# The first six v rows of an expert gather, asked for in turn with the first u rows

## The chip, the cores and the metric

The kernel runs on one core of a Trainium2 chip. The metric is device time in microseconds (us) of one execution; the median of three runs of the kernel before is 3186.94 us (3185.25 to 3187.95). Times in the rows are microseconds from the start of the profiled span, if nothing else is said.

## The reference

Two blocks act on 256 tokens of width 1024, all in float32. The first block has two layers; each is a mixer (differential attention, a short convolution and a gated linear attention, with projections before and after) and then a layer of experts. The second block (gated feed-forward layers, dilated attention, retention) is not touched by the change.

The layer of experts picks for each token, in each of 8 heads, the 16 best of 16384 experts. An expert is one row of `peer_u` and one row of `peer_v`, 1024 numbers each:

```python
ub = jnp.take(u, eb, axis=0)
hb = jax.nn.gelu(jnp.einsum('tkd,td->tk', ub, xb), approximate=False)
vb = jnp.take(v, eb, axis=0)
return jnp.einsum('tk,tkd->td', gb * hb, vb)
```

So each token needs 128 u rows, a dot product with each, a weight from it, and the weighted sum of 128 v rows.

## The kernel before

The first block runs in four stages (two layers by two tiles of 128 tokens). A stage is a mixer and then 128 picks. A pick is one expert for each of 128 tokens: one gather of 128 u rows (one per partition) and one of 128 v rows, 512 of each in all. A "u row" or "v row" below means such a gather of 128 x 1024 numbers. The picks of a stage run while the mixer of the next stage does its projections: every engine has one list of instructions, in which the picks' steps stand in order of the pick's number n, and a table of slots (`DVE_AT`, `ACT_AT`, `PE_AT`, `POOL_AT`, with `BASE`) says behind which n a step of the next mixer stands. The mixer of stage 0 runs before the first pick.

For pick n the engines do this:

- POOL (GpSimd) issues the gathers, `gather_u` (line 3507) and `gather_v` (line 3520), each into a ring of six buffers (`RING`, `urow` and `vrow`). The u row n waits until the dot of row n-6 has been done; the v row n waits until TensorE has used row n-6 (the semaphores `u_rows_used` and `v_rows_used`). In the kernel before, the v row n-18 is asked for behind the u row n (`LAG_V` = 18). The first v row also waits for a store of bias rows (line 3471), since their buffer lies under the v ring.
- VectorE takes the dot product of the u row with the tokens (`dot`, line 2289). After the 16 dots of a head it makes the weights (lines 2297 and 2303). In between it finds the experts of later heads (`route`, lines 2230 to 2281).
- ScalarE puts each weight on a diagonal (line 3143), 19 picks behind.
- TensorE multiplies that diagonal with the v row and sums in PSUM (`weighted_row`, line 1222), 21 picks behind.

The mixer of stage 1 begins among these picks: VectorE squares the tokens behind dot 14 (line 1865), POOL takes the root behind the gathers of n = 20 (line 3430), VectorE scales the tokens behind dot 16 (line 1873), and TensorE turns them behind n = 20 (line 749). The first weighted v row stands behind that, at n = 21, and the projections of stage 1 (line 720) follow from n = 24. Their weights are loaded by SyncE's queue into four buffers (`half`, line 3617), the next one when TensorE has used an earlier one.

Of the kernel before, what the change touches and what calls it, by code (L numbers as in the profile page):

```python
# [49 lines left out]
RING = 6  # L50
# [119 lines left out]
LAG_V, LAG_DIAG, LAG_SUM = 18, 19, 21  # L170
# [71 lines left out]
def program(nc, a, out, scratch, plan):  # L242
    ctx = ExitStack()
    with ctx:
# [3171 lines left out]
        def _(pool):  # L3416
# [84 lines left out]
            def gather_u(n):  # L3501
                u, k = divmod(n, TOPK)
                if k == 0:
                    pool.wait_ge(eid_ready, u + 1)
                if n >= RING:
                    pool.wait_ge(u_used, n - RING + 1)
                G.indirect_dma_start(  # L3507
                    out=urow[:, n % RING, :], out_offset=None, in_=table_u,
                    in_offset=bass.IndirectOffsetOnAxis(ap=eid[:, u % 4, k:k + 1], axis=0)
                ).then_inc(u_ready[n % RING], 16)  # L3510

            def gather_v(n):
                u, k = divmod(n, TOPK)
                if n == 0:
                    pool.wait_ge(toep_stored, 16)
                if n >= RING:
                    pool.wait_ge(v_used, n - RING + 1)
                if n - RING >= SHARED:
                    pool.wait_ge(v_added, n - RING - SHARED + 1)
                G.indirect_dma_start(  # L3520
                    out=vrow[:, n % RING, :], out_offset=None, in_=table_v,
                    in_offset=bass.IndirectOffsetOnAxis(ap=eid[:, u % 4, k:k + 1], axis=0)
                ).then_inc(v_ready[n % RING], 16)

            def first_block():
                mixers = Strewn(stage, early, POOL_AT)
                mixers.upto(-1)
                for n in range(STAGES * PICKS):
                    gather_u(n)
                    if n >= LAG_V:  # L3530
                        gather_v(n - LAG_V)
                    mixers.upto(n)
                for n in range(STAGES * PICKS - LAG_V, STAGES * PICKS):
                    gather_v(n)
# [35 lines left out]
            load_gains()  # L3570
            pool.wait_ge(tab_ready, 16)
            first_block()
            for name, L in plan:
                if name == "final":
# [193 lines left out]
```

## Time and profile before

| what | value |
|---|---|
| median of the runs | 3186.94 us |
| the profiled execution | 3185.09 us, its span 3183.3 us |
| PE busy | 2898.3 us (91%) |
| DVE busy | 1720.8 us (54%) |
| POOL busy | 1213.8 us (38%) |
| DMA queue of the gathers (q0) | 547.27 MB, 43.7% of 16 engines' span |
| DMA queue of weights and the like (q1) | 332.52 MB, 31.7% |
| u gathers, line 3507 | 512, mean issue 1108 ns |
| v gathers, line 3520 | 512, mean issue 1085 ns |

PE is TensorE, DVE VectorE, ACT ScalarE, POOL GpSimd, and SP SyncE. The first u row is asked for at 116.05 us and the last v row at 1683.3 us, so that the picks take about half of the span. The duration of a gather in the lists of instructions is that of its issue on POOL; the rows land later.

### The profile page before, as it was taken

What the parts mean: (1) busy time and instruction counts of PE and PEld (TensorE: products, weight loads), DVE (VectorE), ACT (ScalarE), POOL (GpSimd) and SP (SyncE); (2) the same over time, 40 slices, a digit from 0 to 9 for tenths busy, and PEclk for the clock granted to TensorE, in tenths of its full rate; (3) what the DMA queues carried; (4) which work ended last, traced back from release to release, by engine and by line L of the source; (5) the groups of instructions that cost most, each with busy time, mean ns of one, the idle gap of its engine ahead of it and who ended that gap; (6) DMA issues with size and microseconds to landing.
All of it is one profiled execution on the core that took longest, in us unless ns stands there. A gap on an engine that the chain in (4) does not pass through costs nothing.

```text
span 3183.3 us, 29811 instructions
## 1 busy us (share of the span) xinstructions
PE 2898.3 (91%) x10184; PEld 1631.6 (51%) x10184; DVE 1720.8 (54%) x3855; ACT 827.4 (26%) x2068; POOL 1213.8 (38%) x1117
## 2 busy tenths in 40 slices
PE   8689887898888988869879989999999999999998
PEld 4345333343333433323324767776676776544675
DVE  4586756867558675556653332222775762221664
ACT  3232212322123222212211321111342442121342
POOL 1487776877767767667761000000000002100000
PEclk9899999989999999989999999999999999999999
DMA  7899999999999999999995555663662752334551
GB/s 233 322 379 395 406 404 405 406 400 402 401 404 390 405 392 396 400 396 409 409 392 186 172 132 130 145 150 105 221 208 87 242 195 96 141 118 142 200 198 66
DMA packets 436209, 882.00 MB, mean 277 GB/s; under 512 B 54411, under 2 KB 219051, under 8 KB 435932
## 3 DMA queue, kind: packets, MB, share of 16 engines
q0 software_dynamic: 150112, 547.27, 43.7%
q1 hardware_dynamic: 282864, 332.52, 31.7%
q8 instruction: 83, 1.36, 0.2%
q10 hardware_dynamic: 3084, 0.31, 0.1%
q14 instruction: 66, 0.54, 0.0%
HBM read 878.85 MB, written 1.16 MB: 276 GB/s over the span
## 4 chain that ended last, share of the span: by engine, by line
PE 55%; DMA 15%; POOL 13%; DVE 7%; issue 5%; ACT 3%; SPq 1%; POOLq 0%; ACTq 0%; DVEq 0%
PE pb L1320 13%; PE pb L1222 8%; DMA arena<-in_peer_v,arena 8%; POOL arena L3507 6%; DMA arena<-in_peer_u,arena 6%; POOL arena L3520 6%; PE pb L580 6%; PE pb L1402 5%; PE pb L1527 5%; PE pb L720 4%; PE pb L1539 3%; PE pb L1372 2%; PE pb L599 2%; ACT arena L3235 2%; DVE arena L2289 2%
## 5 line engine op out<-in xcount | busy, mean ns | idle before, releaser
L1222 PE MATMUL pb<-arena,hT 128*128 128x512 f32 x2016 | 975.0, 618 | 182.6 <-DMA arena<-in_peer_v,arena 157.7
L1222 PEld LDWEIGHTS pb<-arena,hT 128*128 128x128 f32 x2016 | 369.9, 194 | 712.5 <-issue 630.3
L2289 DVE CUSTOM_DVE_ANT_0 arena<-arena,xn 128x1024 f32<-128x1024 f32 x410 | 502.5, 1233 | 336.8 <-DMA arena<-in_peer_u,arena 336.3
L3507 POOL DMA_INDIRECT arena<-in_peer_u,arena x512 | 567.4, 1108 | 201.2 <-issue 144.7
L3520 POOL DMA_INDIRECT arena<-in_peer_v,arena x512 | 555.4, 1085 | 216.4 <-issue 125.9
L3430 POOL TENSOR_TENSOR st<-st,mhalf 128x1 f32<-128x1 f32 (+1 forms) x46 | 34.9, 758 | 1470.3 <-DVE st L1796 1193.8
L720 PE MATMUL pb<-arena,hT 128*128 128x512 f32 x752 | 345.3, 601 | 14.8 <-DVE cells L1716 7.4
L1320 PE MATMUL pb<-arena 128*128 128x256 f32 x1280 | 287.0, 381 | 4.4 <-ACT arena L3201 3.2
L1320 PEld LDWEIGHTS pb<-arena 128*128 128x128 f32 x1280 | 243.3, 191 | 43.2 <-issue 9.9
L720 PEld LDWEIGHTS pb<-arena,hT 128*128 128x128 f32 x752 | 141.1, 193 | 185.5 <-issue 162.5
L1320 PE MATMUL pb<-arena,hT 128*128 128x256 f32 x960 | 220.4, 379 | 9.8 <-DMA arena<-in_ffn_w_up 7.7
L2842 ACT ACTIVATE arena<-pb 128x512 f32<-128x512 f32 (+3 forms) x177 | 83.5, 481 | 514.7 <-PE pb L1527 109.7
L3143 ACT ACTIVATE hT<-tab,arena 128x128 f32<-128x128 f32 x512 | 171.8, 389 | 156.6 <-DVE arena L2303 129.3
L1320 PEld LDWEIGHTS pb<-arena,hT 128*128 128x128 f32 x960 | 181.8, 190 | 48.4 <-issue 14.3
L3235 ACT ACTIVATE arena<-arena 32x128 f32<-32x128 f32 x576 | 176.9, 307 | 67.8 <-DVE arena L2491 61.5
L2289 DVE CUSTOM_DVE_ANT_0 arena<-arena,pb 128x1024 f32<-128x1024 f32 x102 | 124.0, 1220 | 104.5 <-DMA arena<-in_peer_u,arena 104.3
L1527 PE MATMUL pb<-hT,arena 128*128 128x256 f32 x768 | 171.2, 385 | 1.7 <-DMA arena<-in_attn_w_in 0.8
L1527 PEld LDWEIGHTS pb<-hT,arena 128*128 128x128 f32 x768 | 147.2, 193 | 23.8 <-DMA arena<-in_attn_w_in 1.4
L580 PE MATMUL pb<-arena,hT 128*128 128x512 f32 x352 | 152.5, 592 | 0.0
L1402 PE MATMUL pb<-arena 128*128 128x512 f32 x330 | 147.8, 593 | 2.2 <-ACT arena L3226 2.2
L2470 DVE TENSOR_TENSOR arena<-arena 128x512 f32<-128x512 f32 x40 | 27.6, 689 | 159.5 <-ACT arena L3206 159.5
L580 PEld LDWEIGHTS pb<-arena,hT 128*128 128x128 f32 x352 | 66.9, 190 | 82.1 <-issue 81.8
(382 smaller groups left out, 2911.6 us busy)
## 6 DMA issues: line engine op xcount, KB each, us to landing
arena<-in_w_in SPq DMA_DIRECT2D x48, 1024.0 KB, 11.7
arena<-in_ffn_w_gate SPq DMA_DIRECT2D x44, 1024.0 KB, 5.3
arena<-in_ffn_w_up SPq DMA_DIRECT2D x44, 1024.0 KB, 7.9
arena<-in_ffn_w_down SPq DMA_DIRECT2D x44, 1024.0 KB, 9.8
arena<-in_attn_w_in SPq DMA_DIRECT2D x72, 512.0 KB, 6.7
arena<-in_peer_w_q SPq DMA_DIRECT2D x32, 1024.0 KB, 11.7
arena<-in_ret_w_in SPq DMA_DIRECT2D x16, 2048.0 KB, 7.8
arena<-in_w_out SPq DMA_DIRECT2D x16, 1024.0 KB, 11.7
```

The source lines that it names most:

```text
L580: ins = nc.tensor.matmul(o, src[:, k, t * P:(t + 1) * P], wk[:, k, :], start=first and k == 0, stop=last and k == KD - 1)
L720: ins = nc.tensor.matmul(o, h1[:, part * (KD // 2) + k, :], wk[:, k, :], start=part == first and k == 0, stop=part != first and k == KD // ...
L1222: ins = nc.tensor.matmul(pb[:, 2 * t + half, :], diag[:, n % DIAGS, :], vrow[:, n % RING, half * CH:(half + 1) * CH], start=n % PICKS == 0 ...
L1320: ins = nc.tensor.matmul(o[:, half * 2 * P:(half + 1) * 2 * P], rows(k), cols[:, :, k, :], start=first and k == 0, stop=k == KD // 2 - 1, ...
L1402: return nc.tensor.matmul(pb[:, bank, :], rows, cols, start=first, stop=last, skip_group_check=True)
L1527: ins = nc.tensor.matmul(o, wk[:, m, k, :], hT[:, k, :], start=k == 0, stop=k == KD - 1)
L1539: ins = nc.tensor.matmul(o, hT[:, k, t * P:(t + 1) * P], wv[:, :, k, :], start=k == 0, stop=k == KD - 1)
L2289: V.tensor_tensor_reduce(out=row, in0=row, in1=xn[:, n // PICKS % NT, :] if n < first else pflat[:, 0:D], scale=1.0, scalar=0.0, op0=ALU.m ...
L3143: A.activation(diag[:, n % DIAGS, :], ident, ACT.Copy, scale=wgt[:, u % 4, k:k + 1]).then_inc(diag_ready, 1)
L3235: ins = A.activation(ffh[b * 32:(b + 1) * 32, j % 2].rearrange("p h (t n) -> p t h n", t=NT)[:, :, :, i * 32:(i + 1) * 32], cells_of[i * 3 ...
L3507: G.indirect_dma_start(out=urow[:, n % RING, :], out_offset=None, in_=table_u, in_offset=bass.IndirectOffsetOnAxis(ap=eid[:, u % 4, k:k + ...
L3520: G.indirect_dma_start(out=vrow[:, n % RING, :], out_offset=None, in_=table_v, in_offset=bass.IndirectOffsetOnAxis(ap=eid[:, u % 4, k:k + ...
```

## The change

In the list of POOL, the first six v rows are asked for each behind the u row of the same number, for n = 0 to 5. For n = 6 to 23 u rows alone are asked for. From n = 24 on, the list is the same as before: u row n, v row n-18. No other engine's list changes.

```diff
--- before.py
+++ after.py
@@ -3527,7 +3527,9 @@
                 mixers.upto(-1)
                 for n in range(STAGES * PICKS):
                     gather_u(n)
-                    if n >= LAG_V:
+                    if n < RING:
+                        gather_v(n)
+                    elif n >= LAG_V + RING:
                         gather_v(n - LAG_V)
                     mixers.upto(n)
                 for n in range(STAGES * PICKS - LAG_V, STAGES * PICKS):
```

POOL's list from the first pick on, first in the kernel before; a row stands for as many like instructions as its x says, and in brackets is what they wait for (`expert_numbers_ready` is the route, `bias_rows_stored` the store of line 3471):

```order
L3430 TENSOR_TENSOR st<-st,mhalf 128x1 [waits dve_wrote_for_pool]
L3507 DMA arena<-in_peer_u,arena 128x1024 [waits expert_numbers_ready]
L3507 DMA arena<-in_peer_u,arena 128x1024 x5
L3507 DMA arena<-in_peer_u,arena 128x1024 [waits u_rows_used] x10
L3507 DMA arena<-in_peer_u,arena 128x1024 [waits u_rows_used,expert_numbers_ready]
L3507 DMA arena<-in_peer_u,arena 128x1024 [waits u_rows_used] x2
L3520 DMA arena<-in_peer_v,arena 128x1024 [waits bias_rows_stored]
L3507 DMA arena<-in_peer_u,arena 128x1024 [waits u_rows_used]
```

Here nineteen u rows go ahead of the first v row. The same place in POOL's list after the change:

```order
L3430 TENSOR_TENSOR st<-st,mhalf 128x1 [waits dve_wrote_for_pool]
L3507 DMA arena<-in_peer_u,arena 128x1024 [waits expert_numbers_ready]
L3520 DMA arena<-in_peer_v,arena 128x1024 [waits bias_rows_stored]
L3507 DMA arena<-in_peer_u,arena 128x1024
L3520 DMA arena<-in_peer_v,arena 128x1024
L3507 DMA arena<-in_peer_u,arena 128x1024
```

The two rows go on in turn until the sixth v row; the wait for the bias rows now stands behind the first u row, and the fifteen u rows without a v row come later. Further on, around the root of stage 1 (line 3430), the kernel before has:

```order
L3507 DMA arena<-in_peer_u,arena 128x1024 [waits u_rows_used]
L3520 DMA arena<-in_peer_v,arena 128x1024
L3507 DMA arena<-in_peer_u,arena 128x1024 [waits u_rows_used]
L3520 DMA arena<-in_peer_v,arena 128x1024
L3430 TENSOR_TENSOR st<-st,mhalf 128x1 [waits dve_wrote_for_pool]
L3507 DMA arena<-in_peer_u,arena 128x1024 [waits u_rows_used]
L3520 DMA arena<-in_peer_v,arena 128x1024
L3507 DMA arena<-in_peer_u,arena 128x1024 [waits u_rows_used]
```

Here the root stands behind u20 and v2. The same place in POOL's list after the change, where the root follows fifteen u rows that have no v row between them:

```order
L3507 DMA arena<-in_peer_u,arena 128x1024 [waits u_rows_used] x10
L3507 DMA arena<-in_peer_u,arena 128x1024 [waits u_rows_used,expert_numbers_ready]
L3507 DMA arena<-in_peer_u,arena 128x1024 [waits u_rows_used] x4
L3430 TENSOR_TENSOR st<-st,mhalf 128x1 [waits dve_wrote_for_pool]
L3507 DMA arena<-in_peer_u,arena 128x1024 [waits u_rows_used] x4
L3520 DMA arena<-in_peer_v,arena 128x1024 [waits v_rows_used]
L3507 DMA arena<-in_peer_u,arena 128x1024 [waits u_rows_used]
L3520 DMA arena<-in_peer_v,arena 128x1024 [waits v_rows_used]
```

The root has moved from behind u20 and v2 to behind u20 alone, and the first v row that waits for a used one (v6) still follows u24.

## Rows read from the trace of the kernel before

**Rows 1.** The page's slices, 40 of equal length: DMA busy tenths, GB/s moved.

```profile
DMA  7899999999999999999995555663662752334551
GB/s 233 322 379 395 406 404 405 406 400 402 401 404 390 405 392 396 400 396 409 409 392 186 172 132 130 145 150 105 221 208 87 242 195 96 141 118 142 200 198 66
```

**Rows 2.** Stretches: length, busy us of each engine (instructions), PE clock, DMA share, GB/s.

```profile
115.00:155.00 40.00, 18.71 (x70) 10.19 (x68) 29.17 (x74) 8.17 (x14) 30.63 (x21) 0.80 1.03 393
155.00:165.00 10.00, 3.80 (x11) 2.59 (x12) 7.09 (x15) 3.23 (x9) 7.96 (x9) 0.50 1.01 394
165.00:185.00 20.00, 20.00 (x59) 9.28 (x58) 17.00 (x54) 5.80 (x13) 16.05 (x13) 0.98 0.94 328
...
305.00:1660.00 1355.00, 1164.40 (x3319) 503.94 (x3317) 876.91 (x2215) 316.43 (x804) 991.30 (x915) 0.98 1.03 402
```

**Rows 3.** Timeline of POOL: start, duration, line, operation, [idle before <- what ended it].

```profile
99.73 0.57 POOL L3471 DMA_DIRECT2D bias_rows<-arena  x1 [20.46 <-ACT arena L2928]
...
116.05 1.07 POOL L3507 DMA_INDIRECT arena<-in_peer_u,arena  x1 [13.78 <-DVE arena L2281]
...
122.44 0.97 POOL L3507 DMA_INDIRECT arena<-in_peer_u,arena  x1 [0.30 <-issue]
125.93 1.68 POOL L3507 DMA_INDIRECT arena<-in_peer_u,arena  x1 [2.53 <-DVE arena L2289]
...
152.18 1.74 POOL L3520 DMA_INDIRECT arena<-in_peer_v,arena  x1 [0.30 <-issue]
...
159.12 0.58 POOL L3430 TENSOR_TENSOR st<-st,mhalf 128x1 f32<-128x1 f32 x1
...
169.94 0.94 POOL L3520 DMA_INDIRECT arena<-in_peer_v,arena  x1 [0.30 <-issue]
...
182.73 1.97 POOL L3520 DMA_INDIRECT arena<-in_peer_v,arena  x1 [0.30 <-issue]
...
189.45 0.94 POOL L3520 DMA_INDIRECT arena<-in_peer_v,arena  x1 [0.30 <-issue]
```

**Rows 4.** Timeline of VectorE around the norm of stage 1.

```profile
153.03 1.22 DVE L1865 CUSTOM_DVE_ANT_0 xn<-x 128x1024 f32<-128x1024 f32 x1
...
154.30 0.15 DVE L1868 TENSOR_SCALAR st<-st 128x1 f32<-128x1 f32 x1
...
155.82 1.23 DVE L2289 CUSTOM_DVE_ANT_0 arena<-arena,xn 128x1024 f32<-128x1024 f32 x1 [0.23 <-DMA arena<-in_peer_u,arena]
...
159.81 1.33 DVE L1873 SCALAR_TENSOR_TENSOR xn<-x,st,grow 128x1024 f32<-128x1024 f32 x1 [2.69 <-POOL st L3430]
```

**Rows 5.** Timeline of TensorE from the start of stage 1.

```profile
161.20 1.97 PE L749 MATMUL pb<-tab,xn 128*128 128x128 f32 x8 [26.71 <-DVE xn L1873]
162.97 5.14 PE L1222 MATMUL pb<-arena,hT 128*128 128x512 f32 x8
...
176.87 3.60 PE L1222 MATMUL pb<-arena,hT 128*128 128x512 f32 x8
...
184.35 7.04 PE L1222 MATMUL pb<-arena,hT 128*128 128x512 f32 x16
```

**Rows 6.** Waits from 115 to 240 us: engine, line <- releaser: total us, times, longest.

```profile
PE pb L1222 <- DMA arena<-in_peer_v,arena: 6.2, 4, 2.9
...
DVE xn L1873 <- POOL st L3430: 2.7, 1, 2.7
```

**Rows 7.** Groups from 125 to 152 us, while u rows alone are asked for.

```profile
L3507 POOL DMA_INDIRECT arena<-in_peer_u,arena x13 | 22.3, 1714 | 6.2 <-issue 3.7 <-DVE arena L2289 2.5
L2289 DVE CUSTOM_DVE_ANT_0 arena<-arena,xn 128x1024 f32<-128x1024 f32 x15 | 18.3, 1225 | 10.3 <-DMA arena<-in_peer_u,arena 10.3
```

**Rows 8.** Groups from 154 to 160 us, as both tables are asked for.

```profile
L3507 POOL DMA_INDIRECT arena<-in_peer_u,arena x3 | 3.1, 1019 | 0.8 <-issue 0.8
...
L3520 POOL DMA_INDIRECT arena<-in_peer_v,arena x2 | 1.9, 942 | 0.6 <-issue 0.6
```

**Rows 9.** DMA issues from 100 to 160 us: count, KB, median us to landing.

```profile
bias_rows<-arena POOLq DMA_DIRECT2D x1, 104.0 KB, 2.6
```

## The prediction

> **What bounds the kernel now.** I read the slices of the page first, for which resource is full while the expert rows are gathered. The DMA line stands at 9 from the third slice to the twenty-first, and 379 to 409 GB/s are moved in each of them [rows 1]. Next came the table by stretches, to see whether the opening of that stretch, which alone is edited, is as full as its body. From 115 to 155 us the DMA share is 1.03 at 393 GB/s, and from 305 to 1660 us it is 1.03 at 402 GB/s: the edited place has no idle DMA. The one poor piece near it is 165 to 185 us, with 0.94 and 328 GB/s [rows 2]. The timelines of POOL, VectorE and TensorE then give the order of events there [rows 3 to 5].
>
> Rows are taken in turn, so I count rows. One is 128 x 4 KB = 0.524 MB. The first u row is asked for at 116.05, and 13 issues lie between the seventh u (125.93) and the first v row (152.18): 26.25 / 13 = 2.02 us per row [rows 3]. That is the price while weights share the DMA: 0.524 MB per 2.02 us is 260 of the 393 GB/s. By 155 us those weights are in. From there a row costs 0.524 / 394 = 1.33 us [rows 2]. The dot of u16, the 17th row asked for, starts at 155.82 after waiting 0.23 us for its row [rows 4], so row 17 lands at 155.8.
>
> TensorE stands still until 161.20 and then starts on the tokens of stage 1. It had waited for "DVE xn L1873", the normalised tokens, and not for a v row [rows 5]. VectorE had waited 2.7 us there for POOL's root [rows 4, 6], which stood in POOL's list behind u20 and v2 and ran at 159.12 [rows 3].
>
> **The change, part by part.**
>
> *Six v issues put earlier.* Nothing is added or removed: in both programs u0 to u23 and v0 to v5, 30 requests, are issued before u24, and after that POOL's list is the same. An issue takes 0.94 us where nothing holds it [rows 8], and with the 0.30 us between two issues (122.44 follows the fifth in this rhythm) six cost 7.4 us. POOL had 2.53 us of idle time before 125.93 [rows 3], so some 5 us push later u issues back. That costs nothing by itself, because the DMA is the slower of the two there: 2.02 us per row against 1.25. Were that cover gone, the cost would be those 5 us.
>
> *The new place of the wait for the bias rows.* The first v row waits for POOL's own store of the bias rows. It is issued at 99.73 [rows 3] and lands 2.6 us later [rows 9], at 102.3, before the first u row. Cost 0. The wait for a used v row starts with v6 in both programs.
>
> *The u rows behind.* u1 to u5 get one to five v rows ahead of them, and u6 to u17 six. u16 becomes row 23: 155.8 + 6 x 1.33 = 163.8. VectorE now has a denser run. u14 becomes row 21, at 155.8 + 4 x 1.33 = 161.1. Then come its dot (1.23), the square for the norm (1.22 and a 0.15 us step), and the dots of u15 and u16 (1.23 each) [rows 4]: 166.2. POOL's root now stands behind u20 alone, which waits for dot 14 (162.3). With an issue of 1.0 to 1.7 us [rows 7, 8] and the root's 0.58 [rows 3] it is done by 164.7, so the 2.7 us wait of before goes. What is late next is the dot itself. The normalised tokens take 1.33 [rows 4], giving 167.5 against 161.14 before: **TensorE starts stage 1 about 6.4 us later.**
>
> *What of the 6.4 us stays.* From 116 to 240 us TensorE waits 6.2 us for v rows, in four places [rows 6]. A TensorE that is late finds these rows there, and by 240 us has nearly made it up. It costs only where the late TensorE holds POOL, by the wait for a used v row. Each group of eight matmuls at line 1222 is two v rows [rows 5]. Row 0 was done before at 162.97 + 5.14 / 2 = 165.5, so now at 171.9 (the granted clock is again low after the stand-still, as it was at 0.50 from 155 to 165 [rows 2]). v6 was issued at 169.94 [rows 3]: +2.0. Row 4 ended at 176.87 + 1.80 = 178.7 [rows 5], now 185.1, and v10 was issued at 182.73: +2.4. Row 6 ended at 184.35 + 1.76 = 186.1, now 192.5, and v12 was issued at 189.45 [rows 3]: +3.1. POOL issues in order, so a late v row makes the u rows behind it late too. Everything after runs at a full DMA, where bytes not moved are not made up. I take the largest of the three, **+3 us**. The bounds are 0 (165 to 185 us was poorly filled anyway, and the request that was late may have been late in any case) and 6.4 (nothing made up). Below zero is not excluded: if the late start fills the poor stretch better, up to (402 - 328) x 20 us = 1.5 MB, or 3.7 us, comes back.
>
> *Sum.* The profiled execution took 3185.09 us (span 3183.3 and 1.8 around it); 3185.1 + 3.0 = 3188.1. The median of the runs is 3186.94, 1.9 above it, so I forecast **3190.0 us**, +0.1%. A measurement of this kernel can tell some 0.2%, 6.4 us, from no change, so this is called no change.
>
> **A rule against the change.** While only u rows are asked for, POOL's issues take 1714 ns on average, with 15 dots of 1225 ns on VectorE beside them [rows 7]. Where no dot runs, they take 942 and 1019 [rows 8]. The Trainium skill, "SBUF — State Buffer", section "SBUF: two separate sides", says that VectorE and GpSimd share one port pair as an exclusive lock, so a VectorE operation can keep GpSimd from writing descriptors and leave the DMA waiting. By that rule the added run of u rows would cost what the first rival below gives, +8 us instead of +3. The trace agrees that the issues are longer, but not that this held the DMA, which was at 1.03 all the while [rows 2].
>
> **The rivals.**
> *Slower: POOL and VectorE in lockstep.* After 155 us no weights fill the DMA. Twelve u rows (u12 to u23) are then asked for with no v row between them, and each must wait for a dot six earlier. If issue and dot alternate as they do from 126 to 152 us, a u row costs 2.02 us instead of 1.33, and the DMA stands idle for the rest: 12 x 0.69 = 8.3 us, 3195.2 us. For it: the 1714 ns issues [rows 7]. Against it: the pitch of 2.02 us there is explained by the shared DMA. It decides if the issues of u12 to u23 take some 1.7 us and the DMA share from 155 to 172 us falls to about 0.7. Chance 0.18.
>
> *Faster: the six v rows ride along.* If the DMA had room before 152 us, the six would cost nothing and be gone from the stretch after it: 6 x 1.33 = 8.0 us, 3178.9 us. Against it stands a share of 1.03 [rows 2]; for it, only the 2.53 us in which POOL was idle [rows 3]. Chance 0.07.
>
> *Nothing happens.* TensorE was not waiting for a v row at 161, the 30 requests are the same, and the lag is lost in 165 to 185 us: 3186.9 us. Chance 0.27.
>
> **How the numbers follow.** My forecast, a lag of 1 to 6 us, has 0.48. No change holds this and the third rival, 0.75 together; slower by over 0.2% (over 3193.3) is the first rival, 0.18; faster by over 0.2% (under 3180.6) is the second, 0.07. The range reaches down to 3183, which takes in the 3.7 us that the poor stretch could give back, and up to 3197, which takes in the lockstep and 2 us of spread. It leaves out most of the second rival.
>
> **What would show it.** Right: POOL's u and v issues alternate from 116 to about 131 us; line 749 starts near 167.5 instead of 161.2; VectorE's wait for POOL's root is gone; v6 is issued near 172; the DMA share from 115 to 155 stays at 1.03; TensorE's waits for v rows before 240 us shrink from 6.2 towards 0. A mean issue of about 1.7 us and a DMA share near 0.7 after 155 us would show the lockstep. The forecast is wrong if TensorE starts no later than 161 us, or if the time moves by more than 6 us while the DMA share from 115 to 185 us is what it was.

## The result and the profile after

| | before | changed |
|---|---|---|
| median of 18 runs each | 3187.05 us | 3192.80 us |
| lowest and highest | 3181.64 to 3191.70 us | 3187.98 to 3196.50 us |
| ratio, 95% interval | | 1.0017 (1.0011 to 1.0023) |
| profiled execution (span) | 3185.09 us (3183.3) | 3195.07 us (3193.3) |

The changed kernel is slower by 5.75 us, a ratio of 1.0017: clear of zero, and within the 0.2% that the prediction called no change. Two later comparisons gave 1.0017 (1.0007 to 1.0027) and 1.0009 (1.0000 to 1.0019).

The first u row is asked for at 119.22 us in this profile, 3.17 us later than before, though nothing ahead of it was edited. Below, a time "behind the first u row" is counted from that row in each profile.

The slices of the page, as in [rows 1]: the DMA is as full as before.

```profile
DMA  6899999999999999999995555663662752334551
GB/s 225 316 363 391 405 405 405 407 403 401 402 404 391 405 398 400 399 396 409 409 384 189 171 132 133 146 151 99 222 209 83 239 196 97 142 119 143 195 198 66
```

The stretches of [rows 2], moved by 3 us (length, busy us of PE, PEld, DVE, ACT and POOL, PE clock, DMA share, GB/s):

```profile
118.00:158.00 40.00, 18.89 (x70) 10.19 (x68) 21.19 (x59) 8.18 (x14) 21.51 (x21) 0.79 1.02 394
158.00:168.00 10.00, 0.00 (x0) 0.00 (x0) 9.15 (x18) 0.28 (x2) 6.82 (x7) 0.50 0.97 359
168.00:188.00 20.00, 17.86 (x53) 9.21 (x54) 19.64 (x59) 5.80 (x15) 15.28 (x13) 0.82 0.90 320
188.00:208.00 20.00, 20.00 (x50) 8.82 (x49) 13.59 (x25) 8.98 (x20) 15.68 (x13) 1.00 0.97 352
...
308.00:1660.00 1352.00, 1158.86 (x3315) 502.60 (x3314) 877.55 (x2218) 318.07 (x807) 983.86 (x915) 0.98 1.03 403
```

The stretch from 185 to 205 us of the kernel before, which the fourth line answers to:

```profile
185.00:205.00 20.00, 20.00 (x49) 8.72 (x47) 12.92 (x22) 7.26 (x17) 16.33 (x13) 1.00 1.03 403
```

The first stretch and the long one move as much as before. The three between lose: (394 - 359) x 10 us, (328 - 320) x 20 and (403 - 352) x 20 are 0.35 + 0.16 + 1.02 = 1.5 MB, 3.8 us at 402 GB/s.

POOL's timeline after, as in [rows 3]: the first u row, v5, u10, the root, v6, v10 and v12.

```profile
119.22 1.07 POOL L3507 DMA_INDIRECT arena<-in_peer_u,arena  x1 [13.78 <-DVE arena L2281]
...
134.31 0.94 POOL L3520 DMA_INDIRECT arena<-in_peer_v,arena  x1 [0.30 <-issue]
...
144.38 0.94 POOL L3507 DMA_INDIRECT arena<-in_peer_u,arena  x1 [3.14 <-DVE arena L2289]
...
167.27 0.85 POOL L3430 TENSOR_TENSOR st<-st,mhalf 128x1 f32<-128x1 f32 x1
...
175.80 1.41 POOL L3520 DMA_INDIRECT arena<-in_peer_v,arena  x1 [1.19 <-PE pb L1222]
...
189.20 0.95 POOL L3520 DMA_INDIRECT arena<-in_peer_v,arena  x1 [0.30 <-issue]
...
195.64 0.95 POOL L3520 DMA_INDIRECT arena<-in_peer_v,arena  x1 [0.68 <-PE pb L1222]
```

The v rows are asked for in turn until 134.31, and u10 already waits 3.14 us for a dot. v6 is issued 56.6 us behind the first u row (53.9 before), v10 70.0 (66.7), v12 76.4 (73.4). v6 and v12 now waited for TensorE; in [rows 3] no v row there did. u24, which stands just ahead of v6 in POOL's list, was itself late, at 54.4 us (52.5 before), behind waits for dots; v10 waited for nothing but POOL's own list.

VectorE after, as in [rows 4]: dot 14, the square, dot 16, and the scaling.

```profile
163.98 1.23 DVE L2289 CUSTOM_DVE_ANT_0 arena<-arena,xn 128x1024 f32<-128x1024 f32 x1
...
165.13 1.22 DVE L1865 CUSTOM_DVE_ANT_0 xn<-x 128x1024 f32<-128x1024 f32 x1
...
167.60 1.22 DVE L2289 CUSTOM_DVE_ANT_0 arena<-arena,xn 128x1024 f32<-128x1024 f32 x1
...
168.82 1.27 DVE L1873 SCALAR_TENSOR_TENSOR xn<-x,st,grow 128x1024 f32<-128x1024 f32 x1
```

The wait for POOL's root is gone; the scaling follows dot 16 without a pause. TensorE after, as in [rows 5]:

```profile
170.15 1.97 PE L749 MATMUL pb<-tab,xn 128*128 128x128 f32 x8 [32.48 <-DVE xn L1873]
171.94 5.31 PE L1222 MATMUL pb<-arena,hT 128*128 128x512 f32 x8
...
186.00 3.60 PE L1222 MATMUL pb<-arena,hT 128*128 128x512 f32 x8
...
193.49 7.04 PE L1222 MATMUL pb<-arena,hT 128*128 128x512 f32 x16
```

Line 749 starts 50.9 us behind the first u row, against 45.2, and the groups with v rows 4 and 6 at 66.8 and 74.3, against 60.8 and 68.3: the list is shifted by 6 us as a whole. Waits from 118 to 243 us, as in [rows 6], with the two by which POOL is held:

```profile
POOL arena L3507 <- DVE arena L2289: 15.6, 9, 3.1
...
PE pb L1222 <- DMA arena<-in_peer_v,arena: 3.9, 2, 2.2
...
POOL arena L3520 <- PE pb L1222: 2.8, 5, 1.2
```

And POOL's u issues from 158 to 172 us, to be set beside [rows 7] (count, busy us, mean ns, idle before):

```profile
L3507 POOL DMA_INDIRECT arena<-in_peer_u,arena x9 | 10.2, 1138 | 4.9 <-DVE arena L2289 3.1 <-issue 1.7
```

### The profile page after: what moved, and what is told of

Read it like the earlier page. It is cut to its first block, busy times and chain, and to the rows that moved or that the text cites. A ratio compares the mean times of both kernels' runs of the same rounds, so it can differ in the third digit from the quotient of the medians.

```text
span 3193.3 us, 29811 instructions
## 1 busy us (share of the span) xinstructions
PE 2895.7 (91%) x10184; PEld 1632.1 (51%) x10184; DVE 1720.9 (54%) x3855; ACT 827.7 (26%) x2068; POOL 1198.0 (38%) x1117
## 4 chain that ended last, share of the span: by engine, by line
PE 53%; DMA 18%; POOL 12%; DVE 8%; issue 5%; ACT 3%; SPq 1%; POOLq 0%; DVEq 0%; ACTq 0%
PE pb L1320 13%; DMA arena<-in_peer_v,arena 10%; PE pb L1222 7%; DMA arena<-in_peer_u,arena 7%; POOL arena L3520 6%; PE pb L580 6%; POOL arena L3507 5%; PE pb L1402 5%; PE pb L1527 5%; PE pb L720 4%; PE pb L1539 3%; PE pb L1372 2%; DVE arena L2289 2%; PE pb L599 2%; ACT arena L3235 2%
## 5 line engine op out<-in xcount | busy, mean ns | idle before, releaser
L3507 POOL DMA_INDIRECT arena<-in_peer_u,arena x512 | 547.0, 1068 | 210.8 <-issue 141.6
```

The lines of the kernel that those rows point to most:

```text
L3507: G.indirect_dma_start(out=urow[:, n % RING, :], out_offset=None, in_=table_u, in_offset=bass.IndirectOffsetOnAxis(ap=eid[:, u % 4, k:k + ...
```

## The experiments

Two theories stood against each other. **A**: the dot of u16 has six v rows ahead of it; TensorE starts late and holds the v ring, and with it POOL and the DMA. **B**: the loss belongs to the run of u rows alone, with which a ring of six buffers cannot keep the DMA full. All runs are in one table. The ratio is to the runs of the kernel before on the same chips (medians 3186.67 to 3188.17 us); the DMA rate is that from 35 to 100 us behind the first u row, and the other times are counted from that row in the run's profile.

| run | median, us | ratio to before (95%) | line 749 | first v row on TensorE | DMA rate, GB/s | last v issue |
|---|---|---|---|---|---|---|
| before, 3 profiles | 3187.05 | 1 | 45.2, 45.0, 44.7 | 46.9, 46.7, 46.5 | 379, 379, 384 | 1567.2, 1566.0, 1567.4 |
| changed, 3 profiles | 3192.80 | 1.0017 (1.0011 to 1.0023) | 50.9, 51.2, 50.8 | 52.7, 53.0, 52.6 | 355, 354, 356 | 1570.8, 1570.5, 1570.3 |
| norm_late | 3189.21 | 1.0010 (1.0001 to 1.0019) | 50.2 | 52.0 | 364 | 1566.5 |
| weights_late | 3195.39 | 1.0033 (1.0021 to 1.0045) | 45.0 | 51.8 | 360 | 1572.5 |
| three_early | 3189.58 | 1.0007 (0.9998 to 1.0015) | 47.3 | 49.1 | 368 | 1569.4 |
| mixer12_after | 3199.91 | 1.0042 (1.0028 to 1.0056) | 42.5 | 62.9 | 332 | 1581.6 |
| norm_early_before | 3189.09 | 1.0005 (0.9997 to 1.0014) | 30.0 | 48.4 | 367 | 1567.8 |
| norm_early_after | 3198.44 | 1.0034 (1.0021 to 1.0047) | 42.0 | 56.9 | 332 | 1571.8 |
| norm_only_before | 3187.48 | 0.9997 (0.9987 to 1.0006) | 30.5 | 44.4 | 382 | 1563.0 |
| norm_only_after | 3190.48 | 1.0015 (1.0005 to 1.0025) | 42.6 | 51.6 | 361 | 1568.6 |

**Both kernels again** (no edit): after_again, before_again, then after_third and before_third on one chip.

> The changed kernel once more, with another profile. Theory A (TensorE starts stage 1 some 6 us later because the dot of u16 has six v rows ahead of it, then holds the v ring, and the DMA loses 3 to 4 us between 50 and 90 us behind the first u row): again +5 to +7 us between the first u row and TensorE's line 749 (45.2 us before, 50.9 in the first profile of the change), a last v issue 3 to 4 us later counted from the first u row, and a time 3 to 6 us over the kernel before. The opening ahead of the first u row (116.05 us before, 119.22 in the first profile of the change) and the part behind the last v row hold the same instructions in both kernels; if their differences (3.2 us each) are chance, they differ here from the first profile. Rival B (what is lost belongs to the run of u rows alone, which leaves the DMA short): the same time, with the loss between 38 and 50 us.

> The kernel before once more, with a second profile. It tells what two profiles of one kernel differ by. If the opening (116.05 us) and the part behind the last v row (1500.0 us) of the first profile are one draw among several, they come out here nearer to the other profiles (119.2 and 1503.3); if they belong to the kernel before, they come out as in its first profile. The time is that of the kernel before within 0.1%.

> The changed kernel, a third profile. Theory A: the first v row on TensorE at 52.5 to 53 us behind the first u row, 3.5 to 4 us of DMA lost by 100 us, the last v row 3 to 5 us later than in the kernel before. In the runs so far the time grew by 5 to 7 us, 2 to 3 more than this. If the rest is chance in the opening, whose granted TensorE clock differs from profile to profile, the opening is here between 116 and 119 us; if the opening is longer because of the change, it is at 119 us or over a third time.

> The kernel before, a third profile, beside the next three on one chip. The part from the first u row to the last v row as in its other two (1567.2 and 1566.0 us, within 2 us); the opening anywhere between 116 and 119 us.

The medians were 3193.85 and 3187.37, then 3190.85 and 3187.50 us. From the first u row to the last v row the three profiles of the changed kernel agree within 0.5 us (mean 1570.55) and those before within 1.4 (1566.87): the two groups lie **3.7 us** apart, and this part of the time is taken as the change's. The stretches of after_again, its opening first, then the two from the first u row to 35 us and from there to 100 us behind it:

```profile
0.00:119.31 119.31, 107.15 (x573) 57.85 (x574) 55.66 (x159) 37.25 (x89) 12.70 (x15) 0.97 0.72 228
119.31:154.31 35.00, 17.66 (x68) 9.67 (x66) 17.80 (x52) 7.80 (x14) 19.52 (x19) 0.81 1.02 393
154.31:219.31 65.00, 48.81 (x128) 22.90 (x129) 52.86 (x114) 19.75 (x42) 50.27 (x39) 0.84 0.96 354
```

The loss lies in the last: (381 - 354) x 65 us = 1.76 MB, 4.4 us at 402 GB/s, where 381 is the mean of before. The opening is as long as in the first profile of the changed kernel. In the third it is shorter, with a clock of 0.99 instead of 0.97:

```profile
0.00:117.59 117.59, 105.22 (x573) 56.12 (x574) 55.64 (x159) 37.23 (x89) 12.70 (x15) 0.99 0.73 231
```

Over all profiles the opening runs from 114.64 us at a granted clock of 1.00 to 122.25 at 0.93, with the same instructions. A single pair of profiles therefore does not show that the 3.2 us of the first comparison's opening are the change's. Nor is it shown that none of them are: in the seven profiles here with v rows moved forward the opening took 119.1 us on average (117.5 to 122.3), in the seven without 117.0 (114.6 to 119.3). The ranges overlap, and no run tells why the same instructions should take longer. The part behind the last v row is no property of a kernel either: 1500.0, 1505.1 and 1503.4 us in the three profiles of before.

**The norm late alone** (gathers as before).

```diff
-BASE[i] + at[name]
+BASE[i] + at[name] + 3 * ((i, name) == (1, "normed"))
```

> The kernel before, with VectorE's scaling of the tokens of stage 1 three picks later (behind dot 19 and its piece of the route, not dot 16); the gathers are as before. Theory A: TensorE starts line 749 about 6 us later (near 167), holds v6 to v13 by 2 to 3 us, and the time grows by 3 to 4 us (3190 to 3191), without any change in the gathers. Rival B (the run of u rows alone): nothing, within 1 us of the kernel before.

TensorE's timeline, and the stretch from 35 to 100 us behind the first u row:

```profile
169.01 1.97 PE L749 MATMUL pb<-tab,xn 128*128 128x128 f32 x8 [30.57 <-DVE xn L1873]
170.77 4.88 PE L1222 MATMUL pb<-arena,hT 128*128 128x512 f32 x8
```

```profile
153.82:218.82 65.00, 49.81 (x131) 23.37 (x132) 46.03 (x107) 19.98 (x42) 51.61 (x41) 0.85 0.97 364
```

The same stretch in two parts, from 39 and from 49 us on, and POOL's v6, which waits for TensorE:

```profile
157.82:167.82 10.00, 0.00 (x0) 0.00 (x0) 7.62 (x23) 1.40 (x4) 7.95 (x9) 0.50 1.03 410
167.82:218.82 51.00, 49.81 (x131) 23.37 (x132) 35.18 (x78) 18.58 (x38) 40.26 (x31) 0.95 0.96 352
```

```profile
174.21 0.94 POOL L3520 DMA_INDIRECT arena<-in_peer_v,arena  x1 [1.92 <-PE pb L1222]
```

Line 749 starts 5 us late with no gather moved, and the DMA falls from 381 to 364 GB/s, 2.7 us, all of it behind the run of u rows. The time grows by 2.5 us, its interval just clear of zero. B, which expected nothing, cannot be the only cause. In this profile the last v row comes no later than before, so the loss was made up further on, and where the 2.5 us of the time come from is not shown by it.

**The weights late alone** (gathers and norm as before).

```diff
-                    if k == 1 and u:
+                    if k == (4 if u == 1 else 1) and u:
```

> The kernel before, with the weights of the first 16 picks taken three picks later (behind dot 20, not dot 17); the gathers and the norm are as before. Theory A, in the part that says that any late first v row on TensorE is enough: the first weighted v row at about 168 instead of 163, 2 to 4 us longer. If only the norm and the projections matter: at most 1 us. Rival B: nothing.

```profile
160.97 1.97 PE L749 MATMUL pb<-tab,xn 128*128 128x128 f32 x8 [26.61 <-DVE xn L1873]
167.75 5.06 PE L1222 MATMUL pb<-arena,hT 128*128 128x512 f32 x8 [4.80 <-issue]
```

The row says "issue", but the first diagonal came only at 167.25, from ScalarE, which had waited for the weights (line 2303):

```profile
167.25 0.69 ACT L3143 ACTIVATE hT<-tab,arena 128x128 f32<-128x128 f32 x2 [11.15 <-DVE arena L2303]
```

```profile
150.93:215.93 65.00, 50.15 (x131) 23.34 (x132) 46.29 (x105) 19.75 (x42) 52.38 (x41) 0.85 0.98 360
```

The norm is in time and the first v row 5 us late, and 360 GB/s are 3.4 us lost: a late first v row is enough, without a late norm. The time grew by 8.7 us, where 2 to 4 were expected. Where the rest came in was not found; the last v row is 5.6 us later than the mean of before.

**Half of the v rows early.**

```diff
-                    if n < RING:
+                    if n < RING // 2:
                         gather_v(n)
-                    elif n >= LAG_V + RING:
+                    elif n >= LAG_V + RING // 2:
```

> Half of the change: three v rows (v0 to v2) in turn with u0 to u2, and v3 to v5 at the places where they stood before (behind u21 to u23). Theory A: u16 has three v rows ahead of it, TensorE starts line 749 some 2 us later than before (47 us behind the first u row), its first v row some 2 to 3 us later, and the time grows by about half of what the change costs, 2 to 3 us (3189 to 3190). Rival B (the run of u rows alone, here fifteen rows, that the ring of six cannot keep the DMA full with): a loss at 40 to 50 us as large as in the changed kernel.

```profile
153.30:218.30 65.00, 52.40 (x135) 24.29 (x136) 49.34 (x112) 19.75 (x42) 50.56 (x42) 0.87 0.99 368
```

The first v row is 2.4 us late instead of 6.0, and the DMA loses 2.1 us instead of 4.2. The time is between the two kernels, but its interval takes in no change. What B expected came true as well. From 39 to 49 us, where u rows alone are asked for, the DMA moved 343 GB/s, no more than the 354 to 363 of the changed kernel (390 to 403 before):

```profile
157.30:167.30 10.00, 1.70 (x8) 1.57 (x8) 9.06 (x19) 1.07 (x4) 7.31 (x7) 0.50 0.94 343
```

**The mixer of stage 1 earlier, in the changed kernel.**

```diff
-BASE = [-PE_AT["qs0"] - 2, -6] + ...
+BASE = [-PE_AT["qs0"] - 2, -12] + ...
```

> The changed kernel with all steps of the mixer of stage 1 six picks earlier on every engine (its norm stands behind dot 10 instead of dot 16). Theory A: line 749 starts about 42 to 43 us behind the first u row, TensorE does the first projections before the first v row, the lag shrinks to 0 to 2 us against the kernel before (3185 to 3189). Rival B: the run of u rows alone is untouched, the lag of 3 to 4 us stays (3190 to 3193).

Both expectations failed. TensorE's timeline shows why: line 749 was early, but its second half waited for ScalarE's copy at line 2870, which stands behind the gelu of the first 16 picks (dot 15). The projections that now stood ahead of the first v row were late, and with them that row.

```profile
161.80 1.12 PE L749 MATMUL pb<-tab,xn 128*128 128x128 f32 x4 [24.07 <-DVE xn L1873]
168.26 1.12 PE L749 MATMUL pb<-tab,xn 128*128 128x128 f32 x4 [5.34 <-ACT arena L2870]
...
182.19 7.04 PE L1222 MATMUL pb<-arena,hT 128*128 128x512 f32 x16
```

The first v row came 16.2 us late, the DMA lost 7.9 us by 100 us, and the last v row is 14.7 us later, in a profile that is the slowest of the five runs (3207.84 us). VectorE waited 6.2 us for TensorE here too (line 1878), so this is no pure case of a late first v row.

**The norm earlier, with the low-rank product**, in both kernels.

```diff
-BASE[i] + at[name]
+BASE[i] + at[name] - 6 * (i == 1 and name in ("sum", "normed", "hT", "tail"))
```

> The kernel before, with the norm of stage 1 (square, root, scaling, turning, and the low-rank product) six picks earlier on the engines that do it; the gathers and the projections stay. VectorE no longer waits for POOL's root behind the gathers, so that the weights of the first picks come some 3 us earlier. Theory A: the first v row on TensorE at about 43 us behind the first u row instead of 46.9, and a time 1 to 3 us under the kernel before, since the DMA is filled better from 50 to 70 us. Rival (only a lateness costs, an earliness is worth nothing): within 1 us of the kernel before.

> The changed kernel with the same earlier norm of stage 1. Theory A: the first v row then waits for the dot of u17 alone, at about 50.5 us behind the first u row instead of 52.7, and the loss shrinks by 1 to 2 us, to 3189 to 3191. If the norm alone had been the cause, the loss goes; rival B: it stays at 3192 to 3193.

Both missed, by my edit: VectorE's copy of the low-rank product was moved ahead of dot 16, and there VectorE waited 6.2 us for TensorE, which hung on the same line 2870. VectorE's timeline of norm_early_before:

```profile
161.72 0.28 DVE L1878 COPY arena<-pb 16x128 f32<-16x128 f32 x1 [6.22 <-PE pb L1061]
```

Instead of earlier, the first v row came later (48.4 and 56.9 us), and 2.3 and 7.9 us of DMA were lost. Theory A does not explain that: v6 did not wait for TensorE in either profile. The u rows were held instead. In norm_early_before the issue of u22, as the held dots ran one behind the other, took 4.19 us (0.99 in the kernel before), and behind it the DMA was all but empty; norm_early_after has such an issue too.

```profile
163.41 4.19 POOL L3507 DMA_INDIRECT arena<-in_peer_u,arena  x1 [0.84 <-DVE arena L2289]
```

```profile
166.00:168.00 2.00, 2.00 (x4) 0.95 (x3) 1.97 (x10) 1.38 (x2) 1.70 (x2) 0.50 0.16 66
```

**The norm alone earlier**, on VectorE and POOL only, in both kernels.

```diff
-BASE[i] + at[name]
+BASE[i] + at[name] - (8 * (name == "sum") + 6 * (name == "normed")) * (i == 1)
```

> The kernel before, with VectorE's square of stage 1 and POOL's root eight picks earlier and VectorE's scaling six, and nothing else: the lists of TensorE and ScalarE are as before. The weights of the first picks then wait for the dot of u17 alone. Theory A, by the line through the runs so far (0.65 us of DMA per us of the first v row on TensorE): first v row at 43 instead of 46.9 us behind the first u row, 2 to 3 us gained, 3184 to 3185. If only a lateness costs: 3187 as before.

> The changed kernel with the same edit. Theory A: the first v row at about 50 us behind the first u row instead of 52.8, about 2 us of DMA lost by 100 us instead of 3.5 to 4, 2 us faster than the changed kernel. What stays over the kernel before is the dot of u17, which has six v rows ahead of it whatever the norm does. If the norm were all of the cause: as the kernel before.

In the changed kernel the first v row came at 51.6 us, and 3.2 us of DMA were lost instead of 4.2. The ratio is 1.0015, and that of the changed kernel on the same chip 1.0009, so the 2 us that were expected back do not show in the time. v6 no longer waited for TensorE, yet most of the loss stayed, and more than half of it lies where u rows alone are asked for. The two parts of the stretch, and v6:

```profile
156.53:166.53 10.00, 1.11 (x4) 0.71 (x4) 9.19 (x16) 0.61 (x2) 8.19 (x6) 0.50 0.91 325
166.53:217.53 51.00, 49.56 (x127) 22.73 (x128) 41.66 (x98) 19.14 (x41) 41.14 (x34) 0.95 0.99 365
```

```profile
173.43 0.94 POOL L3520 DMA_INDIRECT arena<-in_peer_v,arena  x1 [0.30 <-issue]
```

In the kernel before, the first v row came 2.3 us sooner, behind a wait of 3.04 us for the DMA:

```profile
149.84 1.12 PE L749 MATMUL pb<-tab,xn 128*128 128x128 f32 x4 [12.10 <-DVE xn L1873]
159.52 1.11 PE L749 MATMUL pb<-tab,xn 128*128 128x128 f32 x4 [8.56 <-ACT arena L2870]
163.68 6.44 PE L1222 MATMUL pb<-arena,hT 128*128 128x512 f32 x8 [3.04 <-DMA arena<-in_peer_v,arena]
```

The rate did not rise (382 against 381) and the time did not fall. The last v row came 3.9 us earlier in this one profile, but no gain shows in the time. No version beats the kernel before.

**Taken together.** Against 46.7 us before, the first v row is late by 1.7, 2.4, 4.9, 5.1, 5.3, 6.0, 10.2 and 16.2 us in eight kernels; by 100 us the DMA has lost 2.3, 2.1, 3.2, 3.4, 2.7, 4.2, 7.9 and 7.9 us. For all but the least and the most that is 0.5 to 0.9 us for each us of lateness, but the causes differ, as the two parts of the stretch show. Lost time is the missing GB/s against the mean of before (395 and 376), times 10 or 51 us, at 402 GB/s.

| run | 39 to 49 us, GB/s | lost, us | 49 to 100 us, GB/s | lost, us | v6 waits for TensorE, us |
|---|---|---|---|---|---|
| before, 3 profiles | 393, 390, 403 | | 374, 375, 379 | | 0 |
| changed, 3 profiles | 356, 354, 363 | 0.9 | 351, 350, 351 | 3.2 | 1.19, 0.96, 1.18 |
| norm_late | 410 | -0.4 | 352 | 3.0 | 1.92 |
| weights_late | 391 | 0.1 | 350 | 3.3 | 0.99 |
| three_early | 343 | 1.3 | 370 | 0.8 | 0.30 |
| norm_only_after | 325 | 1.8 | 365 | 1.4 | 0 |

With no gather moved, a first v row that is 5 us late loses nothing in the first part and 3.0 and 3.3 us in the second: that is theory A, and the changed kernel loses 3.2 there. The first part is theory B: there the weights are in (their queue moved 5.6 MB in the 35 us behind the first u row and 0.4 MB in the next 14), and u rows alone do not fill the DMA. It costs 0.9 us in the changed kernel, but it is the larger share in three_early and norm_only_after. By this comparison A is the main cause in the changed kernel and B a smaller one. Taking away the wait of v6 does not bring the DMA back: in norm_only_after POOL was late with its u rows instead (u24 at 54.6 us, against 52.3 before). Not all of the loss is gathers. From 35 to 100 us their queue (q0) moved 21.0 MB before and 19.8 after, as means of three, and that of the weights (q1) 3.7 and 3.3. SyncE's loads wait until TensorE has used a buffer, so they come later too, and are some quarter of the loss. What the last v row keeps of all this varies by some 3 us from profile to profile.

## Why the prediction was right

The time lies inside the range, 2.8 us over the forecast of 3190.0, and the difference inside what was called no change, though the growth of 5.75 us is nearly twice the 3.1 forecast. Step by step:

- *The six issues and the wait for the bias rows cost nothing.* Right. The first stretch moves 394 GB/s, as before, and POOL goes on from the first u row to the sixth v row without a gap.
- *The u rows behind.* Right: dot 14 starts 44.8 us behind the first u row (45.0 forecast, 161.1 less 116.05), VectorE's wait for the root is gone, and TensorE starts 5.8 us later (6.4 forecast).
- *What of it stays.* The mechanism was right in the main: v6, v10 and v12 are late by 2.7, 3.3 and 3.0 us (2.0, 2.4 and 3.1 forecast), and the last v row by 3.7 (3 forecast). norm_late shows it alone: u24 is in time there, and v6 and v12 are late by 1.7 and 2.2 us (55.4 and 75.2, against 53.7 and 73.0). In the changed kernel it was not alone. Only 1.19 us of v6's lateness were spent waiting for TensorE, u24 being 1.9 us late by the run of u rows, and v10 did not wait for row 4 at all; that its figure fits is luck. Two terms were too low. The price was taken from the held v rows alone, but the run of u rows also left the DMA at 359 instead of 394 GB/s from 158 to 168 us, 0.9 us for which the sum had no term; that is theory B. And TensorE's waits for v rows before 240 us shrank only from 6.2 to 3.9 us, not towards 0.
- *The sum.* 3.7 us of the measured 5.75 lie between the first u row and the last v row, by the three profiles of each. The opening of the first profile was 3.2 us longer, with the granted clock at 0.96, and the third comparison, whose profile of the changed kernel opens with 0.99, gave 1.0009, some 3 us. The forecast had no term for the opening. Whether the other 2 us of the median are chance or come with the change is not shown, as the openings of the fourteen profiles leave it open.
- *The rival of lockstep.* It fell in the size that it was given. Its condition was an issue of about 1.7 us and a DMA share near 0.7 after 155 us; the issues took 1138 ns and the share was 0.97. POOL waited for the dots (15.6 us in nine waits) before it issued, and so began when they had ended. Its pitch did occur for a few rows: u13 to u16 were asked for 2.0 to 2.4 us apart, from 154.42 to 160.90 us, each behind a wait for a dot, and the 0.9 us above fall there. One reading in the prediction was wrong: it put the short issues of [rows 8] down to a stretch where no dot runs, but the dot at 155.82 [rows 4] runs beside one of them. The third profile of before bears on the rule of the port pair. There the 35 us of u rows ran with 18.0 us of POOL's time instead of the 27.3 us of the other two, and the DMA was as full. The lines are its opening, that stretch, and the next:

```profile
0.00:114.64 114.64, 104.05 (x573) 55.60 (x574) 55.54 (x159) 37.35 (x89) 12.70 (x15) 1.00 0.74 237
114.64:149.64 35.00, 17.93 (x68) 9.70 (x66) 24.46 (x63) 7.80 (x14) 18.01 (x19) 0.82 1.02 390
149.64:214.64 65.00, 53.20 (x136) 24.28 (x136) 47.78 (x110) 19.75 (x42) 52.82 (x43) 0.89 1.00 384
```

  The longer issues, which the Trainium skill ("SBUF — State Buffer", "SBUF: two separate sides") would put down to the lock, did not hold the DMA in this stretch. The rule is not refuted by that. In norm_early_before the issue of 4.19 us began inside the first of three dots that followed closely (163.14 to 166.78 us) and ended 0.8 us behind the third, and from 166 to 168 us the DMA moved only 66 GB/s.
- *The rival of a free ride.* It fell as argued: the DMA had no room, and six rows ahead of u16 are six rows of delay.

## What to carry to other kernels

Where a queue is full, asking earlier for rows that nobody waits for yet puts them ahead of rows that somebody does wait for. Look for the first instruction that stands still on the engine downstream, and what its last wait hangs on: here TensorE waited for a dot, not for a v row. A lateness at such a place costs as much as the full resource loses behind it, and earliness there was worth nothing here, where the next wait (the v row itself) took over. Look also at what is left behind by the move: here a run of u rows alone, which with a ring of six buffers did not keep the DMA full once the weights were in.

## What the runs showed that I had not expected

The same opening took 114.6 to 122.3 us, roughly in step with TensorE's granted clock (1.00 to 0.93), so a single pair of profiles can differ by more than a change of this size. And a step moved earlier in a table of slots can come out later: twice an early step stood ahead of the dots in an engine's list and hung on ScalarE's line 2870.
